# Gathers that add: expert rows scaled at the copy and summed by the DMA in a hybrid decoder step

## The chip, the cores and the metric

The kernel runs on one core of one Trainium2 chip. The metric is device time in microseconds. The runs are repeated executions; one further execution was recorded by the hardware profiler, and all rows come from that one.

## The reference

One decoder layer on a prompt of 512 tokens and on 8 sequences of 8 sampled tokens each (576 rows of 1024 in all): norm, input projection, three branches of attention and a pooling mixer, output projection, and then a mixture of experts. Only the last matters here:

```
h = x + concat(A, P) @ w_out
n = rmsnorm(h)
group = the best of 4 groups; its two best of 4 experts, with gates g1, g2
y = h + g1 * E_1(n) + g2 * E_2(n),   E_e(n) = (silu(n @ w_gate[e]) * (n @ w_up[e])) @ w_down[e]
```

All data are float32, D = 1024, the experts' inner width is 512, and there are 16 experts.

## The kernel before, in words

**Tokens.** The 576 rows are held as five tiles (`TILES`, `ROWS` = 128, 128, 128, 128, 64). The residual h lies in `xh[:, i, :]`, one tile after the other, and the result is made in place there.

**Jobs.** The expert rows are computed in 12 jobs (`NJ`) of 128 seats. A job has 96 seats of an expert of its own and 32 of a fourth expert that three jobs share (`experts_of`). Each token has two seats, one for each of its two experts; `job` and `row` hold which job and which seat. VectorE computes them after the router, and writes matrices `picks[n]` (one for each tile and choice) that have a 1 where a token sits in a row of a job. TensorE multiplies them with `tok_at`, which holds the token numbers by job, to get the list of tokens of each job (`idx`).

**Order of the products.** `product_order` lists gate, up and down products (m = 0, 1, 2) of the jobs. Three jobs go together; only the last three end with job 9 and 10 complete and then job 11's gate, up and down products one after the other. TensorE follows this list, and so do ScalarE (`gate_taken`: Silu of the gate product; `down_taken`: copies the down product's two halves out to `ytok` and issues their store to the table `expert_rows` in HBM) and VectorE (`hidden`: product of the two hidden halves; `hidden_taken`: copies their transposes). Weights come by SP's queue, issued as their slots come free.

**The sum at the end.** Rows of jobs 0 to 10 go through `expert_rows`. After the store of job 10, GpSimd issues ten gathers (indirect DMAs), two for each tile, into ten buffers `yb[i][k]` (L2660). VectorE's `gathered_rows(i)` (L2441) adds two of them to tile i with a multiply by the token's gate. Rows of job 11 are not stored: five matrices `spot[i]` (L2433), which hold each seat's gate where the seat belongs to a token of tile i, are multiplied with job 11's copied rows (L1577), and VectorE adds the result to `xh` (L2513), first the first halves of the five tiles, then the second ones. SP stores each half as it is ready (L937). Ten such matmul groups share seven PSUM banks (`FINAL`).

**What sets the order on VectorE.** In the loop over `order`, at the up product of job 11, VectorE runs the sums of tile 0 first and then the hidden product of job 11:

```
if m == 1 and order[n + 1][1] == j:
    gathered_rows(0)
    hidden(j)
    hidden_taken(j)
```

The sums of the other four tiles follow after the loop. The gate of a seat of the last job (`last_share`) is made by ten matmuls with one column each (L1520) and copied by VectorE (L2431). `link` makes VectorE wait for its own step before the next.

**When an expert is crowded.** If an expert has more than 96 tokens, a second part (`If(more)`) computes the rest. In the profiled execution nothing ran there.

Of the kernel before, what the change touches and what calls it, by code (L numbers as in the profile page):

```python
# [6 lines left out]
F32 = mybir.dt.float32  # L7
# [5 lines left out]
P = 128  # L13
D = 1024
# [83 lines left out]
def experts_of(j):  # L98

    g, m = j // TRIO, j % TRIO  # L100
    return (TRIO + 1) * g + m, (TRIO + 1) * g + TRIO
# [207 lines left out]
def hybrid_step(nc, a, out, scratch):  # L309

    with ExitStack() as ctx:
# [42 lines left out]
        def view(t, o, *shape):  # L354
            n = int(np.prod(shape))
            v = t[:, o:o + n]
            if len(shape) == 2:
                v = v.rearrange("p (a b) -> p a b", b=shape[1])
            if len(shape) == 3:
                v = v.rearrange("p (a b c) -> p a b c", b=shape[1], c=shape[2])  # L360
            return v
# [146 lines left out]
        pair16 = view(kTw, 96, 2, TILES * NE).rearrange("p k (i e) -> p k i e", e=NE)  # L508
        pos, ex = (view(kTw, 256 + i * 10, 2, TILES) for i in range(2))
        slot_f = view(kTw, 276, 2, TILES)  # L510
        last_hot = view(kTw, 300, 2, TILES)
        is_last = view(kTw, 310, 2, TILES)
        last_token, last_share = view(kTw, 320, 1), view(kTw, 321, 1)
        last_at = view(kTw, 322, TILES)
        over_f = view(kTw, 286, 2, TILES)
        in_fourth, base, late, job, row, beyond, which = (view(kTw, 330 + i * 10, 2, TILES) for i in range(7))
# [42 lines left out]
        over_idx = sb("over_idx", [P, 1], I32)  # L559
        passed = sb("passed", [1, 1], I32)  # L560

        at_last = [placed[e, m][0] for e in experts_of(NJ - 1) for m in range(3)]
        spare = [wslot[s] for s in range(8) if s not in at_last]
        yb = [[view(spare[i // 2], (i % 2 * 2 + k) * D, D) for k in range(2)] for i in range(4)] + [xg]
        spot = blocks(pflat[:, 8704:8960], 2) + blocks(KCT[:, 0:2 * P], 2) + blocks(VC[:, 0, :], 1)

        more_rows = expert_area(5 * 4096, D)
# [374 lines left out]
        def _(pe):  # L942
# [574 lines left out]

            pe.wait_ge(routed, routed_at("last_shares"))
            for n in range(2 * TILES):
                last = pe.matmul(BH[:, 0:1], picks[n], last_hot[:, n % 2, n // 2:n // 2 + 1], start=n == 0, stop=n == 2 * TILES - 1)  # L1520
            last.then_inc(last_full, 1)
            gathered_T(0)
            order = product_order()
# [42 lines left out]
                pe.wait_ge(o_y, 2 * NE * MORE)  # L1566


            pe.wait_ge(last_ready, TILES)
            for n in range(2 * TILES):  # L1570
                i, half = n % TILES, n // TILES
                if i == 0:
# [9 lines left out]
        def _(sc):  # L1582
# [211 lines left out]
            def down_taken(j):  # L1794

                if j >= 2:
                    sc.wait_ge(st_y[j % 2], j // 2 * 32)
                for half in range(2):
                    sc.wait_ge((down_half, product)[half], (j + 1, after(2, j))[half])
                    sc.activation(ytok[j % 2][:, half * 512:(half + 1) * 512], BY[half][:, :], ACT.Copy).then_inc(y_taken, 1)  # L1800
                    if j + 1 < NJ:
                        c = slice(half * 512, (half + 1) * 512)
                        sc.wait_ge(y_taken, j * 2 + half + 1)
                        sc.dma_start(scratch["y"].rearrange("(r j) d -> r j d", j=NJ - 1)[0:P, j, c], ytok[j % 2][:, c])\
                            .then_inc(st_y[j % 2], 16)

            more = crowded(sc)
            for m, j in product_order():
                if m == 0:
                    gate_taken(j)  # L1810
                if m == 2:
                    down_taken(j)
# [23 lines left out]
        def _(ve):  # L1836
# [542 lines left out]
            taken(ve, "idx_of_quads")  # L2379
            ve.sem_inc(routed, 1)  # L2380

            link(ve.tensor_scalar(is_last, job, NJ - 1.0, None, ALU.is_equal))
            ve.wait_ge(r_exp, 1)
            link(ve.tensor_reduce(r1[1], r4[1], X, ALU.add))
            link(ve.reciprocal(r1[2], r1[1]))
            link(ve.tensor_scalar(r1[3], r1[7], 1.0, None, ALU.add))
            link(ve.reciprocal(r1[5], r1[3]))
            link(ve.tensor_tensor(gates2[:, 0, :], r1[2], r1[5], ALU.mult))
            link(ve.tensor_tensor(gates2[:, 1, :], gates2[:, 0, :], r1[7], ALU.mult))

            link(ve.tensor_tensor(last_hot, gates2[:, :, :], is_last, ALU.mult))
            ve.sem_inc(routed, 1)

            BG, BU, BX, BH, BY = EXPERT_BANKS
# [33 lines left out]
            def last_spread():  # L2428

                ve.wait_ge(last_full, 1)  # L2430
                link(ve.tensor_copy(last_share, BH[:, 0:1]))  # L2431
                for i in range(TILES):
                    ve.tensor_scalar(spot[i], table["row"], last_at[:, i:i + 1], last_share, ALU.is_equal, ALU.mult)\  # L2433
                        .then_inc(last_ready, 1)

            def gathered_rows(i):

                n = ROWS[i]
                ve.wait_ge(y_ld[i], 32)
                for k in range(2):  # L2440
                    link(ve.scalar_tensor_tensor(xh[0:n, i, :], yb[i][k][0:n, :], gates1[0:n, k, i:i + 1], xh[0:n, i, :],  # L2441
                                                 ALU.mult, ALU.add))

            gathered(0)

# [2 lines left out]
            link(ve.scalar_tensor_tensor(slot_f, pos, float(NE), which, ALU.mult, ALU.add))  # L2448
            link(ve.tensor_copy(slot_i[:, :, :], slot_f))

            link(ve.scalar_tensor_tensor(over_f, row, NJ - 1.0, job, ALU.mult, ALU.add))
            link(ve.tensor_tensor(over_f, over_f, is_last, ALU.subtract))
            link(ve.tensor_scalar(row_i[:, 0], over_f, EARLY - 1.0, None, ALU.min))
            link(ve.tensor_scalar(over_f, slot_f, -float(FIRST), None, ALU.add))
            link(ve.tensor_scalar(row_i[:, 1], over_f, 0.0, None, ALU.max))
            link(ve.tensor_scalar(inside[:, :, :], over_f, 0.0, None, ALU.is_lt))
            ve.sem_inc(routed, 1)

            link(ve.tensor_tensor(gates1[:, :, :], gates2[:, :, :], inside[:, :, :], ALU.mult))
            link(ve.tensor_tensor(gates2[:, :, :], gates2[:, :, :], gates1[:, :, :], ALU.subtract))  # L2460
            link(ve.tensor_scalar(is_last, is_last, -1.0, 1.0, ALU.mult, ALU.add))
            link(ve.tensor_tensor(gates1[:, :, :], gates1[:, :, :], is_last, ALU.mult))
            link(ve.tensor_scalar(last_at, table["tile"], -1.0, last_token, ALU.mult, ALU.add))

            last_spread()
# [5 lines left out]
            for n, (m, j) in enumerate(order):  # L2471
                if n + 1 < len(order) and order[n + 1][0] == 2:
                    if m == 1 and order[n + 1][1] == j:
                        gathered_rows(0)
                        hidden(j)
                        hidden_taken(j)
                        continue
                    hidden_taken(order[n + 1][1])
                if m == 1:
                    hidden(j)  # L2480
                if m == 2 and j + TRIO < NJ:
                    turned_rows(j + TRIO)
            for i in range(1, TILES):
                gathered_rows(i)
            ve.sem_inc(early_added, 1)


            with ve.If(more):
                with ve.Fori(0, NE) as e:
                    with ve.Fori(0, MORE) as t:  # L2490
                        n = e * MORE + t
                        ve.wait_ge(o_x, n + 1)
                        ve.tensor_tensor(xgT[0][:, 4:8, :], BX[1][:, :].rearrange("p (k t) -> p k t", k=4), bc(g2_rows[:, 4:8], P), ALU.mult)\
                            .then_inc(o_xc, 1)
                        ve.wait_ge(o_gu, n + 1)
                        ve.wait_ge(o_sg, n + 1)
                        ve.tensor_tensor(sg[0], sg[0], BU[0][:, :], ALU.mult).then_inc(o_he, 1)
                        ve.wait_ge(o_ht, n + 1)
                        ve.tensor_copy(heT[0], BH[:, :].rearrange("p (k t) -> p k t", k=4)).then_inc(o_hc, 1)
                for i in range(TILES):  # L2500
                    m = ROWS[i]
                    ve.wait_ge(o_yl, 32 * (i + 1))
                    for k in range(2):
                        ve.scalar_tensor_tensor(xh[0:m, i, :], over_yb[k][0:m, :], gates2[0:m, k, i:i + 1], xh[0:m, i, :],
                                                ALU.mult, ALU.add).then_inc(o_add, 1)
                        ve.wait_ge(o_add, 2 * i + k + 1)


            for n in range(2 * TILES):
                i, half = n % TILES, n // TILES  # L2510
                x = xh[0:ROWS[i], i, half * 512:(half + 1) * 512]
                ve.wait_ge(last_full, n + 2)
                ve.tensor_tensor(x, bank[FINAL[n % 7]][0:ROWS[i], :], x, ALU.add).then_inc(y_ready, 1)  # L2513


        @block.gpsimd
        def _(po):
# [12 lines left out]
            for j in range(5):  # L2530
                po.dma_start(scratch["tokens"].rearrange("(p c) a -> p (c a)", p=P)[:, 16 * j:16 * j + 16], idx[:, 0:16])\
                    .then_inc(ld_zero, 16)
            po_pages, turns = {}, []

            def page_numbers(b):
# [118 lines left out]
            po.wait_ge(st_y[1], 32 * (NJ // 2 - 1))  # L2654
            po.wait_ge(product, after(2, NJ - 2))
            po.wait_ge(blocks_turned, QUADS * (NJ - BY_PE))
            for i in range(TILES):
                n = ROWS[i]
                for k in range(2):
                    po.indirect_dma_start(yb[i][k][0:n, :], None, scratch["y"], bass.IndirectOffsetOnAxis(row_i[0:n, 0, k, i:i + 1], 0))\  # L2660
                        .then_inc(y_ld[i], 16)


            with po.If(crowded(po)):
# [153 lines left out]
```

## Time and profile before

| | us |
|---|---|
| median of 3 runs | 727.58 |
| lowest and highest | 723.72, 727.69 |
| the profiled execution | 722.75 |
| its span, first to last instruction | 721.1 |
| TensorE busy | 689.0 (96%) |
| VectorE busy | 281.7 (39%) |
| ScalarE busy | 169.1 (23%) |
| GpSimd busy | 273.2 (38%) |

TensorE has matmuls under way in nearly all of the span. A busy share alone tells little of a stage: what a stage waits for is read from the chain of waits, and how fast its matmuls go from the granted clock, which is 1.00 (2.4 GHz) or 0.50 (1.2 GHz).

### The profile page before, as it was taken

Reading aid. Unit: us, or ns where it says so; the run is one execution under the profiler, and the core shown is the slowest. Engines: PE = TensorE matmul, PEld = TensorE weight load, DVE = VectorE, ACT = ScalarE, POOL = GpSimd, SP = SyncE. Lnnn points to the kernel's source line nnn. Section 1 sums busy time; section 2 is a strip of 40 time slices with the busy share of each in tenths; the row PEclk is TensorE's granted clock in tenths of the full one; section 3 lists DMA queues with packets and bytes.
Section 4 is the critical chain, followed back from the end, with each engine's and each line's share of the span. In section 5 each row is a group of like instructions: output and inputs, shape, how many; then the busy total and the mean of one; then the engine's idle time right before and its main releaser. Section 6 shows DMA issues by size and latency. Waiting matters only on the chain.

```text
span 721.1 us, 15001 instructions
## 1 busy us (share of the span) xinstructions
PE 689.0 (96%) x5740; PEld 345.0 (48%) x5740; DVE 281.7 (39%) x737; ACT 169.1 (23%) x358; POOL 273.2 (38%) x424
## 2 busy tenths in 40 slices
PE   6999999999979889998999999999999999999988
PEld 3555455874667556877555455333333332333322
DVE  1200036038668877877121165214202410430047
ACT  3100031137647563643022120001100100010100
POOL 2465246988488674873000003403400520200060
PEclk9999999999989999999999998999999999999999
DMA  9967605048940599989891165899999999999974
GB/s 296 272 173 246 191 11 116 10 146 225 229 118 3 157 299 311 303 265 268 303 426 77 58 249 197 300 387 399 410 413 423 420 421 408 425 425 411 404 264 146
DMA packets 88126, 191.18 MB, mean 265 GB/s; under 512 B 16486, under 2 KB 59894, under 8 KB 83565
## 3 DMA queue, kind: packets, MB, share of 16 engines
q1 hardware_dynamic: 70549, 150.10, 58.1%
q0 software_dynamic: 12640, 31.98, 14.1%
q10 hardware_dynamic: 4864, 8.13, 3.0%
q8 instruction: 46, 0.75, 0.4%
q14 instruction: 27, 0.22, 0.1%
HBM read 173.57 MB, written 16.70 MB: 264 GB/s over the span
## 4 chain that ended last, share of the span: by engine, by line
PE 58%; DVE 4%; DMA 1%; issue 1%; ACT 1%; POOL 0%; DVEq 0%; ACTq 0%; POOLq 0%
PE bank L1465 33%; PE bank L1359 8%; PE bank L1301 2%; PE bank L1577 1%; PE bank L1379 1%; PE bank L1204 1%; PE bank L1501 1%; PE bank L1350 1%; PE bank L1237 1%; PE bank L1207 1%; PE bank L1388 1%; DMA arena<-expert_rows,row_i 1%; DVE arena L2183 1%; DMA expert_rows<-proj 1%; PE bank L1196 1%
## 5 line engine op out<-in xcount | busy, mean ns | idle before, releaser
L1465 PE MATMUL bank<-arena,proj 128*32 128x512 f32 x1728 | 239.3, 600 | 0.8 <-issue 0.8
L1465 PEld LDWEIGHTS bank<-arena,proj 128*32 128x32 f32 x1728 | 67.0, 111 | 123.0 <-issue 122.5
L979 PE MATMUL bank<-arena,amT 128*128 128x454 f32 x256 | 102.0, 557 | 0.8 <-DVE amT L1855 0.8
L2649 POOL DMA_INDIRECT proj<-normed_rows,idx_of_quads x40 | 45.1, 1128 | 147.4 <-DVE proj L2410 129.3
L2547 POOL DMA_DIRECT2D arena<-in_cache_cmp_kv x128 | 68.6, 536 | 51.2 <-issue 43.4
L979 PEld LDWEIGHTS bank<-arena,amT 128*128 128x128 f32 x256 | 48.9, 194 | 49.7 <-issue 48.5
L1465 PE MATMUL bank<-amT,proj 128*32 128x512 f32 x288 | 70.1, 592 | 0.0
L2554 POOL DMA_DIRECT2D arena<-in_cache_slc_kv x96 | 56.8, 595 | 18.3 <-PE bank L996 6.3
L2419 DVE TENSOR_TENSOR proj<-proj,bank 128x512 f32<-128x512 f32 x12 | 8.3, 688 | 112.2 <-PE bank L1465 112.2
L2567 POOL COPY arena<-arena 128x268 f32<-128x268 f32 x64 | 37.8, 645 | 26.4 <-PE bank L976 18.8
L1465 PE MATMUL bank<-queries_and_bias,proj 128*32 128x512 f32 x288 | 42.7, 593 | 0.0
L2633 POOL COPY queries_of_sample<-mats 128x512 f32<-128x512 f32 x1 | 0.6, 608 | 92.1 <-PE bank L1379 92.1
L1653 ACT ACTIVATE arena<-arena,st 128x512 f32<-128x512 f32 (+3 forms) x48 | 26.6, 555 | 33.7 <-DVE st L2091 33.7
L2410 DVE STREAM_TRANSPOSE proj<-proj 128x256 f32<-128x256 f32 x40 | 22.5, 620 | 22.3 <-DMA proj<-normed_rows,idx_of_quads 22.3
L2660 POOL DMA_INDIRECT arena<-expert_rows,row_i x8 | 8.2, 1024 | 60.1 <-DMA expert_rows<-proj 58.0
L1359 PE MATMUL bank<-arena,amT 128*128 128x512 f32 x64 | 29.0, 595 | 0.0
L1800 ACT ACTIVATE queries_of_sample<-bank 128x512 f32<-128x512 f32 x12 | 7.2, 598 | 85.7 <-PE bank L1465 80.4
L1465 PEld LDWEIGHTS bank<-amT,proj 128*32 128x32 f32 x288 | 18.3, 110 | 18.7 <-issue 18.7
L1792 ACT ACTIVATE proj<-bank 128x512 f32<-128x512 f32 x12 | 7.2, 598 | 83.9 <-PE bank L1465 83.9
L2091 DVE CUSTOM_DVE_ANT_0 arena<-bank,queries_and_bias 128x512 f32<-128x512 f32 (+3 forms) x48 | 21.8, 488 | 12.6 <-PE bank L1136 11.6
L1800 ACT ACTIVATE proj<-bank 128x512 f32<-128x512 f32 x12 | 7.2, 597 | 79.8 <-PE bank L1465 67.8
L1465 PEld LDWEIGHTS bank<-queries_and_bias,proj 128*32 128x32 f32 x288 | 11.6, 110 | 27.9 <-issue 27.9
(401 smaller groups left out, 1032.2 us busy)
## 6 DMA issues: line engine op xcount, KB each, us to landing
arena<-in_w_down SPq DMA_DIRECT2D x14, 2048.0 KB, 19.2
arena<-in_w_gate SPq DMA_DIRECT2D x12, 2048.0 KB, 16.9
arena<-in_w_up SPq DMA_DIRECT2D x10, 2048.0 KB, 18.9
arena<-in_cache_cmp_kv POOLq DMA_DIRECT2D x128, 64.0 KB, 2.5
arena<-in_cache_cmp_kv SPq DMA_DIRECT2D x128, 64.0 KB, 2.2
queries_and_bias<-in_w_up SPq DMA_DIRECT2D x4, 2048.0 KB
amT<-in_w_gate SPq DMA_DIRECT2D x3, 2048.0 KB, 20.2
arena<-in_w_in SPq DMA_DIRECT2D x3, 1816.0 KB, 9.2
```

The lines of the kernel that those rows point to most:

```text
L979: last = pe.matmul(ps(("in", c, i))[0:n, 0:WC], xnT[:, k, i * P:i * P + n], w_in[c % 2][:, k, :], start=k == 0, stop=k == KC - 1)
L1301: pe.matmul(ps(name)[64 * s:64 * s + 64, 0:P], PT[:, k // 4, c0:c0 + 64], value_pages(2 * t + s, k // HALF_PAGES, k % HALF_PAGES), start=k ...
L1359: last = pe.matmul(ps(("h", i, half))[0:n, :], amT[:, k, i * P:i * P + n], out_matrix(k, half), start=k == 0, stop=k == KC - 1)
L1465: ins = pe.matmul(dst[part, :], rows[:, part], own if q < TRIO else shared, start=start, stop=stop)
L1653: sc.activation(z, z, ACT.Exp, bias=st[:, m:m + 1], scale=-1.0, accum_out=st[:, d:d + 1]).then_inc(p_e, 1)
L1800: sc.activation(ytok[j % 2][:, half * 512:(half + 1) * 512], BY[half][:, :], ACT.Copy).then_inc(y_taken, 1)
L2091: read(ve.tensor_tensor_reduce(pS[u % 4][:, k, 0:n], ps(("p_s", u, k))[:, 0:n], dist[:, SEQ - n:SEQ], -SLOPES[g + G * k], 3e38, ALU.add, A ...
L2410: ve.transpose(x[:, :, q * LANES:(q + 1) * LANES], xg[j % 2][:, q * QD:(q + 1) * QD].rearrange("p (i k) -> p k i", k=KC))\
L2547: po.dma_start(sides[:, b // 4, b % 4 * PAGES + k, :], src).then_inc(ld_last, 16)
L2554: po.dma_start(pages[b % 4][:, first:first + count, k, :], src)\
L2567: po.tensor_copy(chunk_out(r, d), chunk_in(d)).then_inc(regrouped, 1)
L2649: po.indirect_dma_start(xg[j % 2][:, q * QD:(q + 1) * QD], None, scratch["n2"].rearrange("n (a c) -> (n a) c", a=QUADS), bass.IndirectOffs ...
```

## The change

ScalarE multiplies each copied row by its seat's gate (`gate_of_seats`, one column for each job), made by the same ten matmuls with twelve columns instead of one. What the rows in `expert_rows` hold is then ready to be added. The ten gathers at the end go straight into `xh` and add there (`compute_op=ALU.add`): the five first ones, then the five second ones, each behind a wait for the first of its tile. Tokens whose row is not in the table gather row `EARLY` of it, which GpSimd fills with zeros at the start. `gathered_rows` and the buffers `yb` are gone, and the matrices `spot` hold ones. VectorE's last additions wait for a tile's two gathers.

```diff
-        last_hot = view(kTw, 300, 2, TILES)
-        is_last = view(kTw, 310, 2, TILES)
-        last_token, last_share = view(kTw, 320, 1), view(kTw, 321, 1)
+        last_token, gate_of_seats = view(kTw, 320, 1), view(kTw, 544, NJ)
+        not_last = view(kTw, 300, 2, TILES)
...
             for n in range(2 * TILES):
-                last = pe.matmul(BH[:, 0:1], picks[n], last_hot[:, n % 2, n // 2:n // 2 + 1], start=n == 0, stop=n == 2 * TILES - 1)
+                last = pe.matmul(BH[:, 0:NJ], picks[n], tok_at[:, n % 2, n // 2, :], start=n == 0, stop=n == 2 * TILES - 1)
...
-            pe.wait_ge(last_ready, TILES)
+            pe.wait_ge(last_ready, 1 + TILES)
...
-                    sc.activation(ytok[j % 2][:, half * 512:(half + 1) * 512], BY[half][:, :], ACT.Copy).then_inc(y_taken, 1)
+                    sc.activation(ytok[j % 2][:, half * 512:(half + 1) * 512], BY[half][:, :], ACT.Copy, scale=gate_of_seats[:, j:j + 1])\
+                        .then_inc(y_taken, 1)
...
             more = crowded(sc)
+            sc.wait_ge(last_ready, 1)
...
-            link(ve.tensor_scalar(is_last, job, NJ - 1.0, None, ALU.is_equal))
+            ve.tensor_tensor(tok_at, jobs, spread(job.rearrange("p k (i a) -> p k i a", a=1), 3, NJ), ALU.is_equal)
+            link(ve.tensor_scalar(not_last, job, NJ - 1.0, None, ALU.not_equal))
...
+            link(ve.tensor_tensor(r1[5], r1[5], table["valid"], ALU.mult))
...
-            link(ve.tensor_tensor(last_hot, gates2[:, :, :], is_last, ALU.mult))
+            for k in range(2):
+                last = ve.tensor_tensor(tok_at[:, k], tok_at[:, k], bc(gates2[:, k, :], NJ), ALU.mult)
+            link(last)
...
-                link(ve.tensor_copy(last_share, BH[:, 0:1]))
+                ve.tensor_copy(gate_of_seats, BH[:, 0:NJ]).then_inc(last_ready, 1)
                 for i in range(TILES):
-                    ve.tensor_scalar(spot[i], table["row"], last_at[:, i:i + 1], last_share, ALU.is_equal, ALU.mult)\
-                        .then_inc(last_ready, 1)
-
-            def gathered_rows(i):
-
-                n = ROWS[i]
-                ve.wait_ge(y_ld[i], 32)
-                for k in range(2):
-                    link(ve.scalar_tensor_tensor(xh[0:n, i, :], yb[i][k][0:n, :], gates1[0:n, k, i:i + 1], xh[0:n, i, :],
-                                                 ALU.mult, ALU.add))
+                    ve.tensor_scalar(spot[i], table["row"], last_at[:, i:i + 1], None, ALU.is_equal).then_inc(last_ready, 1)
...
-            link(ve.scalar_tensor_tensor(over_f, row, NJ - 1.0, job, ALU.mult, ALU.add))
-            link(ve.tensor_tensor(over_f, over_f, is_last, ALU.subtract))
-            link(ve.tensor_scalar(row_i[:, 0], over_f, EARLY - 1.0, None, ALU.min))
...
+            link(ve.scalar_tensor_tensor(over_f, row, NJ - 1.0, job, ALU.mult, ALU.add))
+            link(ve.tensor_tensor(not_last, not_last, inside[:, :, :], ALU.mult))
+            link(ve.scalar_tensor_tensor(over_f, over_f, -float(EARLY), not_last, ALU.add, ALU.mult))
+            link(ve.tensor_scalar(row_i[:, 0], over_f, float(EARLY), None, ALU.add))
...
-            link(ve.tensor_scalar(is_last, is_last, -1.0, 1.0, ALU.mult, ALU.add))
-            link(ve.tensor_tensor(gates1[:, :, :], gates1[:, :, :], is_last, ALU.mult))
...
                     if m == 1 and order[n + 1][1] == j:
-                        gathered_rows(0)
                         hidden(j)
...
-            for i in range(1, TILES):
-                gathered_rows(i)
-            ve.sem_inc(early_added, 1)
...
                 ve.wait_ge(last_full, n + 2)
+                ve.wait_ge(y_ld[i], 32)
                 ve.tensor_tensor(x, bank[FINAL[n % 7]][0:ROWS[i], :], x, ALU.add).then_inc(y_ready, 1)
...
+            po.dma_start(scratch["y"][EARLY:EARLY + 1, :].rearrange("a (p c) -> (a p) c", p=P), idx[:, 0:D // P].bitcast(F32)).then_inc(ld_zero, 16)
...
-            for i in range(TILES):
-                n = ROWS[i]
-                for k in range(2):
-                    po.indirect_dma_start(yb[i][k][0:n, :], None, scratch["y"], bass.IndirectOffsetOnAxis(row_i[0:n, 0, k, i:i + 1], 0))\
-                        .then_inc(y_ld[i], 16)
+            po.wait_ge(ld_zero, 16 * 6)
+            for k in range(2):
+                for i in range(TILES):
+                    n = ROWS[i]
+                    if k:
+                        po.wait_ge(y_ld[i], 16)
+                    po.indirect_dma_start(xh[0:n, i, :], None, scratch["y"], bass.IndirectOffsetOnAxis(row_i[0:n, 0, k, i:i + 1], 0),
+                                          compute_op=ALU.add).then_inc(y_ld[i], 16)
```

## Rows read from the trace of the kernel before

**Rows 1.** The page's first part: engine, busy us, share, instructions.

```profile
PE 689.0 (96%) x5740; PEld 345.0 (48%) x5740; DVE 281.7 (39%) x737; ACT 169.1 (23%) x358; POOL 273.2 (38%) x424
```

**Rows 2.** The chain of waits at the end: start us, us, what.

```profile
681.90 0.61 ACT proj L1800
...
682.53 4.65 DMA expert_rows<-proj
...
689.16 5.62 DMA arena<-expert_rows,row_i
...
694.80 1.30 DVE xh L2441
...
697.45 0.70 DVE proj L2419
...
699.68 8.73 PE bank L1465 x64
708.41 9.28 PE bank L1577 x20
...
717.71 0.68 DVE xh L2513
```

**Rows 3.** VectorE's timeline at the end: start us, us, what, idle before.

```profile
699.49 7.88 DVE L2441 SCALAR_TENSOR_TENSOR xh<-arena,gates,xh 128x1024 f32<-128x1024 f32 x6
...
710.72 3.08 DVE L2513 TENSOR_TENSOR xh<-bank,xh 128x512 f32<-128x512 f32 x5 [0.72 <-PE bank L1577]
```

**Rows 4.** TensorE's timeline, the last matmuls of job 11's up product.

```profile
694.95 0.60 PE L1465 MATMUL bank<-queries_and_bias,proj 128*32 128x512 f32 x3
```

**Rows 5.** Stretches: length, busy us by engine, granted clock, DMA share, GB/s.

```profile
695.60:699.65 4.05, 0.66 (x4) 0.42 (x5) 3.23 (x5) 0.00 (x0) 3.23 (x3) 1.00 1.00 383
699.65:703.10 3.45, 3.42 (x20) 0.95 (x24) 3.38 (x3) 0.00 (x0) 1.79 (x1) 0.51 1.03 340
663.80:670.80 7.00, 7.00 (x66) 1.97 (x66) 1.38 (x2) 0.00 (x0) 0.00 (x0) 1.00 1.05 431
337.00:339.25 2.25, 1.20 (x13) 1.00 (x10) 1.49 (x6) 0.78 (x3) 0.00 (x0) 1.00 1.05 257
431.80:436.90 5.10, 4.04 (x32) 3.74 (x32) 4.07 (x22) 0.31 (x2) 1.57 (x2) 0.99 0.07 11
436.90:440.75 3.85, 3.82 (x5) 1.05 (x4) 1.24 (x8) 1.28 (x1) 0.43 (x1) 0.57 0.78 257
...
560.00:680.00 120.00, 120.00 (x1108) 36.94 (x1104) 26.00 (x38) 11.36 (x19) 18.68 (x16) 1.00 1.02 419
```

**Rows 6.** DMA queues from 687 to 706 us: packets, MB, share; median us to landing.

```profile
q0 software_dynamic: 1312, 4.72, 74.6%
...
proj<-expert_rows,row_i POOLq DMA_INDIRECT x2, 5.9
```

**Rows 7.** GpSimd's timeline, near the start and at the end.

```profile
26.22 8.81 POOL L2547 DMA_DIRECT2D arena<-in_cache_cmp_kv  x15 [20.12 <-issue]
...
699.75 1.79 POOL L2660 DMA_INDIRECT proj<-expert_rows,row_i  x1 [0.30 <-issue]
```

**Rows 8.** ScalarE's groups by form: busy us, mean ns, idle before.

```profile
L1634 ACT ACTIVATE amT<-bank,cols 128x512 f32<-128x512 f32 x4 | 2.7, 687 | 10.7 <-PE bank L1029 10.7
```

**Rows 9.** The chain of waits in the routing.

```profile
432.17 2.39 PE bank L1428 x20
...
440.93 2.36 PE bank L1520 x20
```

**Rows 10.** VectorE's timeline in the routing.

```profile
431.02 0.28 DVE L2354 TENSOR_TENSOR proj<-small,kTw 128x120 f32<-128x120 f32 x1
...
438.21 0.17 DVE L2391 TENSOR_TENSOR kTw<-gates,kTw 128x10 f32<-128x10 f32 x1
...
449.22 0.16 DVE L2431 COPY kTw<-bank 128x1 f32<-128x1 f32 x1
```

**Rows 11.** ScalarE's timeline, the first Silu.

```profile
454.20 0.60 ACT L1792 ACTIVATE proj<-bank 128x512 f32<-128x512 f32 x1 [15.96 <-PE bank L1465]
```

More of the change, by code:

```diff
@@ L560, in hybrid_step @@
         passed = sb("passed", [1, 1], I32)
-        at_last = [placed[e, m][0] for e in experts_of(NJ - 1) for m in range(3)]
-        spare = [wslot[s] for s in range(8) if s not in at_last]
-        yb = [[view(spare[i // 2], (i % 2 * 2 + k) * D, D) for k in range(2)] for i in range(4)] + [xg]
         spot = blocks(pflat[:, 8704:8960], 2) + blocks(KCT[:, 0:2 * P], 2) + blocks(VC[:, 0, :], 1)
@@ L1803, in down_taken @@
                         sc.wait_ge(y_taken, j * 2 + half + 1)
-                        sc.dma_start(scratch["y"].rearrange("(r j) d -> r j d", j=NJ - 1)[0:P, j, c], ytok[j % 2][:, c])\
+                        sc.dma_start(scratch["y"][0:EARLY, :].rearrange("(r j) d -> r j d", j=NJ - 1)[0:P, j, c], ytok[j % 2][:, c])\
                             .then_inc(st_y[j % 2], 16)
             more = crowded(sc)
+            sc.wait_ge(last_ready, 1)
             for m, j in product_order():
@@ L2482, in _ @@
                     turned_rows(j + TRIO)
-            for i in range(1, TILES):
-                gathered_rows(i)
-            ve.sem_inc(early_added, 1)
             with ve.If(more):
+                for i in range(TILES):
+                    ve.wait_ge(y_ld[i], 32)
+                ve.sem_inc(early_added, 1)
                 with ve.Fori(0, NE) as e:
@@ L2512, in _ @@
                 ve.wait_ge(last_full, n + 2)
+                ve.wait_ge(y_ld[i], 32)
                 ve.tensor_tensor(x, bank[FINAL[n % 7]][0:ROWS[i], :], x, ALU.add).then_inc(y_ready, 1)
@@ L2656, in _ @@
             po.wait_ge(blocks_turned, QUADS * (NJ - BY_PE))
-            for i in range(TILES):
-                n = ROWS[i]
-                for k in range(2):
-                    po.indirect_dma_start(yb[i][k][0:n, :], None, scratch["y"], bass.IndirectOffsetOnAxis(row_i[0:n, 0, k, i:i + 1], 0))\
-                        .then_inc(y_ld[i], 16)
+            po.wait_ge(ld_zero, 16 * 6)
+            for k in range(2):
+                for i in range(TILES):
+                    n = ROWS[i]
[3 more added lines that the diff above has]
+                                          compute_op=ALU.add).then_inc(y_ld[i], 16)
             with po.If(crowded(po)):
@@ L2812 @@
                "tokens": nc.dram_tensor("token_of_slot", (NE * CAP, 1), I32).ap(),
-               "y": nc.dram_tensor("expert_rows", (EARLY, D), F32).ap(),
+               "y": nc.dram_tensor("expert_rows", (EARLY + 1, D), F32).ap(),
                "more_y": nc.dram_tensor("more_expert_rows", (NE * MORE * P, D), F32).ap()}
```

## The prediction

> **What bounds the kernel now.** I read the page's engine line first, then the chain of waits from its end backwards, then the timelines of the engines that it names, then stretches with the granted clock. The engine line says that TensorE is busy 96% of the span [rows 1], so only a wait that TensorE ends up in can matter. The chain shows one such wait near the end [rows 2]: ScalarE copies the second half of job 10's rows (681.90), the copy is stored, the first two gathers follow, the second of them lands at 694.78, VectorE adds two gathered rows to tile 0 (2.6 us from 694.80), and only then, at 697.45, comes the product of job 11's two hidden halves, which TensorE's last transposes and its last down product wait for. TensorE's up product of job 11 had ended at 694.95 + 0.60 = 695.55 [rows 4]. So the sums of tile 0 hold up the last down product; the other eight sums (699.49 on) run beside it and end at 710.0, and the final additions start at 710.72 [rows 3].
>
> The second thing to see is the clock [rows 5]. In the 4.05 us after the up product TensorE works 0.66 us; in the 3.45 us after that its granted clock is 0.51, the lower level (1.2 GHz). The last down product takes 8.73 us [rows 2], where the same 64 matmuls take 7.00 at full clock [rows 5]: 1.73 us lost.
>
> From 708.41 to the last addition TensorE is the bound: twenty matmuls in 9.28 us [rows 2]. The additions take 3.08 / 5 = 0.62 us each when nothing holds them [rows 3], and the span ends 3.4 us after the last one starts (717.71).
>
> **What goes away.** (a) Tile 0's sums no longer stand ahead of the last hidden product. It can start about 0.1 us after the up product, at 695.65 instead of 697.45: 1.80 us, all on the chain. (b) TensorE's thin stretch shrinks from 4.1 us to 4.1 - 1.8 = 2.3 us with the same 0.66 us of work. The nearest row with a hole in it, 2.25 us with 1.20 us busy, stays at 1.00 [rows 5]; against it, a stretch with 4.04 of 5.10 us busy in short matmuls is followed by one at 0.57 [rows 5]. I take the full clock: another 1.73 us. Price if not: that 1.73 us back. Were the gathers on time, the span would end at 721.1 - 1.80 - 1.73 = 717.6. The eight other sums were covered by the down product; taking them away is worth nothing.
>
> **What is added early, all covered.** Ahead of the matmuls that once picked the last job's shares VectorE gets a compare over 120 columns (0.28 us), one small product (0.17) and, for one product of ten columns, two of sixty (at most 0.28 more) [rows 10]: its end at 438.38 moves to 439.1 at most, and TensorE takes it up at 440.93 [rows 9]. Cover 1.8 us; uncovered it would cost at most 0.73. The twenty matmuls with 12 columns instead of 1 cost 0.03 us (2.39 against 2.36 [rows 9]). After the first gathered rows VectorE has one linked step less, so its copy of the seats' gates comes no later than 449.22 [rows 10]. ScalarE now waits for that copy, and all its Silus and copies stand behind the wait; the first Silu starts at 454.20 [rows 11], 5 us later. The zeroed row is one more DMA on GpSimd's queue, in a stretch where it then idles 20.12 us [rows 7]; its semaphore is long up when the gathers ask for it.
>
> **The scaled copies.** Plain 128x512 copies take 0.60 us (0.61 in the chain [rows 2]), with a scale per partition 0.69 [rows 8]: 0.09 us. Only the copy at 681.90 is on the chain, so the gathers start 0.1 us later. The other 23 lie beside TensorE.
>
> **The gathers, the term that decides.** Before: ten gathers, 4.72 MB, 74.6% of 16 engines over 19 us = 14.2 us of transfer [rows 6]. The last is issued at 699.75 [rows 7] and lands 5.9 us later [rows 6], at 705.65. So landing = 691.4 + transfer time. After: the same ten, five first ones, then five second ones, each of which GpSimd issues only when the first of its tile has landed. That wait is no loss: at 25.5 us of transfer (below) tile 0's first lands at 691.4 + 25.5 / 9 = 694.2 (nine full gathers' worth), when most of the first ones are still queued. Nothing is queued behind on GpSimd but the end. VectorE's final addition of tile i now waits for both; behind it stand all later additions, the stores that SP issues, and TensorE from its eighth matmul on (seven banks). The order is five first halves, then five second halves, so after tile 4's second gather six additions remain, and the span ends 5 x 0.62 + 3.4 = 6.5 us after that landing.
>
> No row shows a gather that adds. From below: the read of the destination costs nothing, 14.2 us; the landing is at 705.7, and TensorE's 717.6 stands. From above: three passes, one each for reading the row, reading the destination and writing, each at a gather's price, 42.6 us; no row excludes even more, none suggests it. Between: both reads at the rate at which weights stream (419 GB/s [rows 5]), 2 x 4.72 / 0.419 = 22.5 us; or the gather as it is plus one more read of its bytes at that rate, 14.2 + 11.3 = 25.5 us. I take 25.5, since it keeps what scattered rows cost here and adds the one thing that is new. Stores of the first halves of tiles 0 to 2 (0.79 MB) fall into the same time, 1.9 us more. Landing 691.4 + 0.1 + 25.5 + 1.9 = 718.9, end 725.4: 4.3 us later than before, and (a) and (b) are swallowed.
>
> The sum here has the addition cost one more read and no more. The Trainium skill ("Collectives: The Full Stack", "The bandwidth ceiling: the fold count and why AG ≠ RS ≠ AR") says of the adding step of a collective that it "needs two source reads", and gives half the rate of a copy. By that rule the gathers would take 28.4 us and the sum would be 7.2 us, the second rival's price; no run here shows it.
>
> **The sum and the level.** The profiled execution took 722.75 us (span 721.1), the median of the runs shown is 727.58, 4.8 above it, and they go from 723.72 to 727.69. So 722.75 + 4.3 = 727.1 at the level of the profile, 731.9 at that of the median; I say 729. One per cent (7.2 us) is about what a measurement of this kernel can tell from no change. Chance of this case (transfer between 19.6 and 28.4 us, change between -3.5 and +7.2): 0.43.
>
> **Rivals.**
> 1. The addition is hidden. The final additions are late only from a landing of 711.1 on, that is 19.6 us of transfer. Below that: -3.5 us, 719.2. For it: 5 us of slack over the plain gather. Against it: the plain gathers already fill the engines. 0.22.
> 2. The addition doubles or trebles a row's time in the DMA engines, and VectorE's final additions wait for it. Place: tile 4's second gather. Price: 28.4 us gives a landing at 721.8, an end at 728.3, +7.2 (730.0); 42.6 us gives +21.4 (744.2). It is slower than before from 23.1 us of transfer and stores on (landing 714.6), slower by 1% from 28.4 us of gathers on. For it: the 14.2 us are those of a transfer that only reads and writes, and the destination must now be read as well, in the same engines. Against it: reads and writes could overlap. 0.30.
> 3. The gathers are on time but the clock falls all the same: only 1.8 us, 721.0. 0.05.
>
> No case gives 7 us less; faster by over 1% has 0.05 for scatter of the level alone. Slower by over 1% is rival 2 and a little scatter, 0.32. Within 1%: 0.63. The range goes from 720 (rival 1, a little above the profile's level) to 740 (a transfer of 33 us at the level of the median, 38 at that of the profile); about 0.07 lies below it and 0.12 above.
>
> **What would show it.** (a): the last hidden product near 695.7, no sum ahead of it. (b): the clock at 1.00 after 698 and a down product of 7.0 us. Gathers: their queue's time, 14 us or 25 or 28 in all; the landing of the fifth second one; a wait of VectorE's final addition on a gather instead of on TensorE. Early part: TensorE's job 0 starts where it did. The prediction is wrong if the adding gathers cost what plain ones do, or over twice that, or if the kernel moves before 680 us.

## The result, and the profile after

The changed kernel is slower by about 0.4%: its median is 727.75 us against 725.18 us (twenty runs of each), ratio 1.0044 with a 95% interval of [1.0026, 1.0061], which is +3.2 us (1.9 to 4.4). The ratio leaves out one far slower run of the kernel before (745.02 us) and is not the quotient of the two medians. Forecast were +4.3 us, a change of less than 1%. The profiled execution took 728.09 us with a span of 726.4 us; that of before took 722.75 with 721.1.

These two spans lie 5.3 us apart, more than the medians, so I cut each at one event: the start of ScalarE's copy of job 10's second half, the first line of [rows 2]. Before, it starts at 681.90 and 39.2 us of span follow. After, it starts at 684.31 and 42.1 us follow. I call the stretch from there to the end of the span **the tail**; the change made it 2.9 us longer (forecast: 4.3, which is a tail of 43.5). The 2.4 us ahead of it come back below.

The chain of waits of the changed kernel, at the end (start us, us, what). It answers to [rows 2].

```profile
684.31 0.70 ACT proj L1796
685.03 4.54 DMA expert_rows<-proj
...
690.31 1.59 POOL xh L2655
...
695.90 9.92 DMA xh<-expert_rows,row_i
...
706.28 1.54 POOL xh L2655
...
708.12 11.42 DMA xh<-expert_rows,row_i
...
720.91 2.39 DVE xh L2504 x4
```

TensorE has left the end of the chain. It now runs through two gathers one after the other: the fourth first one lands at 705.82, which lets GpSimd issue the last two second ones, and the very last, issued at 708.12, lands at 719.54. The six additions that are left follow it. VectorE's timeline shows the same from the other side (start us, us, line, operation, idle before and what ended it; answers to [rows 3]):

```profile
698.12 0.69 DVE L2421 TENSOR_TENSOR proj<-proj,bank 128x512 f32<-128x512 f32 x1 [23.58 <-PE bank L1461]
...
709.66 0.69 DVE L2504 TENSOR_TENSOR xh<-bank,xh 128x512 f32<-128x512 f32 x1 [9.42 <-DMA xh<-expert_rows,row_i]
712.15 0.69 DVE L2504 TENSOR_TENSOR xh<-bank,xh 128x512 f32<-128x512 f32 x1 [1.79 <-PE bank L1573]
...
718.00 0.69 DVE L2504 TENSOR_TENSOR xh<-bank,xh 128x512 f32<-128x512 f32 x1 [2.59 <-DMA xh<-expert_rows,row_i]
719.63 3.67 DVE L2504 TENSOR_TENSOR xh<-bank,xh 64x512 f32<-64x512 f32 x6 [0.94 <-DMA xh<-expert_rows,row_i]
```

The ten sums are gone, and the hidden product of job 11 has nothing ahead of it. VectorE then idles, and the final additions (L2504) of the first halves are let go one by one, where before five ran freely behind the sums and the rest behind TensorE. The profile puts four of the five waits down to gathers and the one before 712.15 to TensorE; but TensorE's matmuls for that tile had ended by 709.33, so there too the gather is the likely releaser.

The stretches of the changed kernel around TensorE's thin spot, and the last down product (columns as in [rows 5]: length, busy us of PE, PEld, DVE, ACT, POOL, granted clock, DMA share, GB/s); then the down product in TensorE's timeline:

```profile
697.95:700.30 2.35, 0.68 (x8) 0.42 (x4) 1.38 (x2) 0.00 (x0) 2.04 (x2) 1.00 0.98 183
700.30:707.40 7.10, 7.06 (x65) 2.43 (x65) 0.00 (x0) 0.69 (x1) 4.92 (x4) 1.00 1.06 198
701.00:704.00 3.00, 3.00 (x32) 1.10 (x28) 0.00 (x0) 0.00 (x0) 2.15 (x3) 1.00 1.04 203
```

```profile
700.34 7.07 PE L1461 MATMUL bank<-arena,proj 128*32 128x512 f32 x64 [0.83 <-issue]
```

The thin spot shrank from 4.05 to 2.35 us, the clock stayed at 2.4 GHz, and the product took 7.07 us instead of 8.73. Read the last columns as well: the DMA engines are full (share 1.04) and move 203 GB/s.

The gathers' queue over 685 to 722 us (packets, MB, share of the 16 engines), and their median time to landing; they answer to [rows 6]:

```profile
q0 software_dynamic: 1312, 4.72, 67.9%
...
xh<-expert_rows,row_i POOLq DMA_INDIRECT x10, 10.0
```

That is 0.679 x 37 = 25.1 us of transfer for the bytes that took 14.2 us before. Of GpSimd's five second gathers (answers to [rows 7]) two wait for a first one, and not for long; the other three follow 0.30 us after the issue before them:

```profile
703.40 1.55 POOL L2655 DMA_INDIRECT xh<-expert_rows,row_i  x1 [0.55 <-DMA xh<-expert_rows,row_i]
706.28 1.54 POOL L2655 DMA_INDIRECT xh<-expert_rows,row_i  x1 [1.32 <-DMA xh<-expert_rows,row_i]
```

### The profile page after: what moved, and what is told of

Its sections match the earlier page's. It is cut to its first block, busy times and chain, and to the rows that moved or that the text cites. A ratio compares the mean times of both kernels' runs of the same rounds, so it can differ in the third digit from the quotient of the medians.

```text
span 726.4 us, 15002 instructions
## 1 busy us (share of the span) xinstructions
PE 688.4 (95%) x5740; PEld 346.1 (48%) x5740; DVE 269.1 (37%) x729; ACT 171.2 (24%) x358; POOL 277.0 (38%) x425
## 4 chain that ended last, share of the span: by engine, by line
PE 55%; DVE 4%; DMA 4%; issue 1%; ACT 1%; POOL 1%; DVEq 0%; POOLq 0%; ACTq 0%
PE bank L1461 32%; PE bank L1355 8%; DMA xh<-expert_rows,row_i 3%; PE bank L1297 2%; PE bank L1375 1%; PE bank L1200 1%; PE bank L1346 1%; PE bank L1497 1%; PE bank L1233 1%; POOL xh L2655 1%; PE bank L1203 1%; PE bank L1384 1%; DVE arena L2181 1%; PE bank L1175 1%; DMA expert_rows<-proj 1%
## 5 line engine op out<-in xcount | busy, mean ns | idle before, releaser
L2655 POOL DMA_INDIRECT xh<-expert_rows,row_i x10 | 15.2, 1522 | 62.0 <-DMA expert_rows<-proj 58.0
L1796 ACT ACTIVATE queries_of_sample<-bank,kTw 128x512 f32<-128x512 f32 x12 | 8.2, 687 | 81.9 <-PE bank L1461 75.7
L1796 ACT ACTIVATE proj<-bank,kTw 128x512 f32<-128x512 f32 x12 | 8.3, 688 | 79.3 <-PE bank L1461 67.3
L992 PE MATMUL bank<-xh,arena 64*64 64x134 f32 x512 | 18.9, 297 | 6.0 <-POOL xh L2559 5.1
```

The lines of the kernel that those rows point to most:

```text
L992: last = pe.matmul(ps(("cmp", r, par))[64 * g:64 * g + 64, 0:2 * SIDE], w_cmp[r][rows, d, :], chunks[r][d % RING][rows, g, :], start=d == ...
L2655: po.indirect_dma_start(xh[0:n, i, :], None, scratch["y"], bass.IndirectOffsetOnAxis(row_i[0:n, 0, k, i:i + 1], 0), compute_op=ALU.add).th ...
```

## The experiments

**The theory:** the end waits for the last of ten gathers, because an addition in the DMA makes the gathers' transfer about 1.7 times as long (14.2 to 25.1 us); without that, taking the sums away gives about 3.5 us in the tail. **The rivals:** something else that came with the change holds up the tail (the order of the gathers with its waits on GpSimd, the scaled copies, the zeroed row, the code in the routing); the 3.5 us were never to be had, or come from moving the sums and not from taking them away; or only the order of the final additions is at fault.

Tails are compared rather than spans alone, since the copy that starts them lies anywhere from 681.3 to 684.8 us in these profiles.

### Plain gathers in the changed kernel

Everything is kept, order and waits too, but the gathers overwrite. The residual and each token's first row are lost by this.

```diff
 po.indirect_dma_start(xh[0:n, i, :], None, scratch["y"], ...,
-                      compute_op=ALU.add).then_inc(y_ld[i], 16)
+                      ).then_inc(y_ld[i], 16)
```

> The changed kernel with plain gathers in the place of the adding ones (they overwrite the tile of xh, so the residual and the first expert row are lost); order, waits and all else as changed. Theory A (the addition itself is the cost: it makes the ten gathers take 25 us of the DMA engines instead of 14): the gathers' queue takes about 14 us, tile 4's second gather lands before VectorE's additions ask for it, and the end is TensorE's: from the copy of job 10's second half to the end of the span 35.8 us (39.2 before, 42.1 changed), so 3.4 us less than before, ratio about 0.995. Rival B (the new order is the cost: second gathers that wait for the first of their tile, and the late waits on VectorE): as late as the changed kernel, ratio about 1.004. Rival C (the hidden product's earlier start and the kept clock are worth nothing at the end): ratio 1.000.

Measured: 721.38 us, ratio to the kernel before 0.9964 [0.9941, 0.9988]; tail 719.6 - 683.80 = 35.8 us. The chain at the end, then the same stretch as above:

```profile
699.83 7.07 PE bank L1461 x64
706.91 9.28 PE bank L1573 x20
716.21 0.68 DVE xh L2504
```

```profile
701.00:704.00 3.00, 3.00 (x32) 1.10 (x28) 0.00 (x0) 0.41 (x1) 1.30 (x2) 1.00 1.03 406
```

The three us before that stretch, in the kernel with plain gathers and then in the changed one:

```profile
698.00:701.00 3.00, 1.82 (x16) 0.92 (x20) 0.98 (x2) 0.00 (x0) 1.73 (x3) 1.00 1.03 255
```

```profile
698.00:701.00 3.00, 1.31 (x12) 0.76 (x16) 1.38 (x2) 0.00 (x0) 2.69 (x2) 1.00 1.04 195
```

The queue over 685 to 722 us, with plain gathers:

```profile
q0 software_dynamic: 1312, 4.72, 39.7%
```

TensorE is back at the end. Dropping the addition alone takes 6.3 us off the tail (42.1 to 35.8) and brings the gathers from 25.1 to 0.397 x 37 = 14.7 us, with DMA engines as full, and 406 GB/s moved in that stretch instead of 203, though only 255 instead of 195 in the one before it. So the order, the waits, the scaled copies and the routing code do not hold up the tail by themselves. The plain gathers also take GpSimd 0.6 us less each to issue; that is not what the adding ones wait for, since the DMA engines are full all the while (share 1.04). And the 3.5 us of the removed sums were real: 39.2 - 35.8 = 3.4.

### The kernel before, with tile 0's sums moved behind the hidden product

```diff
                     if m == 1 and order[n + 1][1] == j:
-                        gathered_rows(0)
                         hidden(j)
...
-            for i in range(1, TILES):
+            for i in range(TILES):
                 gathered_rows(i)
```

> The kernel before with one thing changed: the two sums of tile 0 stand behind the last hidden product and its copy, ahead of the other eight sums. Theory A: the hidden product starts 1.8 us earlier and the clock stays at 1.00 (down product 7.0 us instead of 8.7), but ten sums of 1.28 us now run from about 697.8 to 710.6, and the additions start 0.7 us later, at 711.3, one every 0.62 us: the last starts at 716.9 instead of 717.7, so only 0.8 us of the 3.5 come out, ratio about 0.999; VectorE, not TensorE, is the last to wait. Rival C: the product starts earlier but the clock falls all the same and the end does not move: 1.000. Rival D (all of it is gained, since the additions were never short of VectorE): 0.995.

Measured: 724.18 us, ratio 1.001 [0.9989, 1.0032]; tail 722.4 - 683.51 = 38.9. VectorE's timeline at the end:

```profile
697.31 0.69 DVE L2419 TENSOR_TENSOR proj<-proj,bank 128x512 f32<-128x512 f32 x1 [23.58 <-PE bank L1465]
...
699.36 10.52 DVE L2441 SCALAR_TENSOR_TENSOR xh<-arena,gates,xh 128x1024 f32<-128x1024 f32 x8
709.91 2.59 DVE L2441 SCALAR_TENSOR_TENSOR xh<-proj,gates,xh 64x1024 f32<-64x1024 f32 x2
713.23 6.06 DVE L2512 TENSOR_TENSOR xh<-bank,xh 128x512 f32<-128x512 f32 x10 [0.72 <-PE bank L1577]
```

The hidden product goes early and the down product takes 7.07 us here too, but ten sums now stand between 699.36 and 712.50, and the final additions start at 713.23, 29.7 us after the copy, where in [rows 3] it was 28.8 (710.72 - 681.90). Of the 0.8 us that were expected to come out, 0.3 did (39.2 - 38.9). What the wait and the clock gave back is lost again on VectorE. The gain needs fewer sums, not sums elsewhere. This kernel has the old routing code and yet its tail starts at 683.51.

### Half the adding gathers

The five second gathers are left out, so each token's second row is missing.

```diff
-            for k in range(2):
+            for k in range(1):
                 for i in range(TILES):
...
-                ve.wait_ge(y_ld[i], 32)
+                ve.wait_ge(y_ld[i], 16)
```

> The changed kernel with only the five first adding gathers (each token's second expert row of jobs 0 to 10 is left out). Theory A: the DMA engines spend half of 25.1 us, 12.6 us, all lands by 705, the end is TensorE's: 35.8 us from the copy of job 10's second half, ratio about 0.995, the same as with ten plain gathers. Rival B: the same, since no second gather waits. Rival C: 1.000.

Measured: 721.73 us, ratio 0.9957 [0.9933, 0.9981]; tail 719.9 - 684.08 = 35.8. The stretch and the queue:

```profile
701.00:704.00 3.00, 3.00 (x33) 1.10 (x29) 0.00 (x0) 0.13 (x1) 0.00 (x0) 1.00 1.04 202
```

```profile
q0 software_dynamic: 656, 2.36, 34.5%
```

Five adding gathers take 0.345 x 37 = 12.8 us, half of 25.1 and less than ten plain ones (14.7), and the tail is the one that TensorE sets. The addition is no fixed price that the end has to pay: 12.8 us of adding gathers cost the tail nothing, 25.1 us cost it 6.3. This run does not tell the transfers from the waits between gathers, which are gone here too; the plain gathers, which keep the waits, do.

### A third pass

Five more adding gathers, the first rows once more (so they are counted twice); a single execution.

```diff
-            for k in range(2):
+            for r, k in enumerate((0, 1, 0)):
...
-                    if k:
-                        po.wait_ge(y_ld[i], 16)
+                    if r:
+                        po.wait_ge(y_ld[i], 16 * r)
...
-                ve.wait_ge(y_ld[i], 32)
+                ve.wait_ge(y_ld[i], 48)
```

> The changed kernel with five more adding gathers (the first ones once more, each behind the second of its tile; those rows are counted twice). Theory A (transfer time of adding gathers sets the end one for one): the gathers' queue takes 37.6 us instead of 25.1, and the end comes 12.5 us later, 54.6 us after the copy of job 10's second half. Rival B (the end is set by the latency of a chain of waits, first landing and then second): one more latency of about 10 us from issue to landing for each tile, some of it overlapped, 5 to 10 us later.

Measured: 737.82 us; tail 736.2 - 681.72 = 54.5. The chain at the end, and the queue over 685 to 736 us:

```profile
681.72 0.70 ACT proj L1796
...
703.27 11.73 DMA xh<-expert_rows,row_i
715.26 1.54 POOL xh L2655
...
717.10 12.16 DMA xh<-expert_rows,row_i
...
730.64 2.39 DVE xh L2504 x4
```

```profile
q0 software_dynamic: 1968, 7.08, 73.5%
```

Fifteen gathers take 0.735 x 51 = 37.5 us: 12.8, 25.1 and 37.5 for one, two and three passes. The tail grows by 12.4 us with the third pass, all of it, since there is no slack left, and more than the 5 to 10 us of rival B. This copy starts at 681.72, with the new routing code in the kernel.

### Additions ordered by tile

In the changed kernel the final products, additions and stores go tile by tile (both halves of tile 0, then of tile 1, ...), so that only two additions, not six, wait for tile 4. The line shown stands in TensorE's and in VectorE's loop; SP's stores change in the same way.

```diff
-                i, half = n % TILES, n // TILES
+                i, half = n // 2, n % 2
```

> The changed kernel with another order of the final matmuls, additions and stores: both halves of tile 0, then both of tile 1, and so on; gathers as changed. Theory A (the DMA engines are full until tile 4's second gather has landed, and stores that fall into that time push it back): two additions instead of six stand behind the last landing, 2.5 us less, but the stores of tiles 0 to 3 that can now go before it are 2.1 MB instead of 0.8 or so, up to 3.1 us more of the engines' time; from the copy of job 10's second half the last landing moves from 35.2 us to 36 to 38.3, the end from 42.1 us to 40 to 42. Rival B (stores find room beside the adding gathers): the landing stays at 35.2 us and the end comes at 39.6, 2.5 us less than changed, as early as before.

Measured: 727.75 us against 724.91, ratio 1.0042 [1.0018, 1.0067]; tail 722.7 - 681.26 = 41.4. Chain and VectorE's last additions:

```profile
706.33 11.12 DMA xh<-expert_rows,row_i
```

```profile
717.54 1.28 DVE L2504 TENSOR_TENSOR xh<-bank,xh 64x512 f32<-64x512 f32 x2 [0.35 <-DMA xh<-expert_rows,row_i]
```

The stores' queue from 706 us to the last landing (719.54 in the changed kernel, 717.45 here), first the changed kernel, then this one:

```profile
q1 hardware_dynamic: 420, 0.77, 15.6%
```

```profile
q1 hardware_dynamic: 565, 1.04, 24.7%
```

Four additions fewer stand behind the landing, but the landing itself comes 36.2 us after the copy (717.45 - 681.26) instead of 35.2. Not 2.1 MB of stores went out ahead of it, as expected, but 1.04 instead of 0.77: most of them are issued too late for it. They take 0.247 x 11.45 = 2.8 us of the engines instead of 0.156 x 13.54 = 2.1, which is most of that 1.0 us. What is left behind the landing shrinks from 6.9 to 5.2 us, so the tail gains 0.7 by profile, and the ratio is that of the changed kernel: the order is not at fault.

### Adding gathers for two tiles, sums for three

Tiles 0 to 2 are gathered plainly, as before, and summed by VectorE (six plain additions, the rows being scaled already); tiles 3 and 4 get adding gathers.

```diff
...
+            for i in range(3):
+                ve.wait_ge(y_ld[i], 32)
+                for k in range(2):
+                    link(ve.tensor_tensor(xh[:, i, :], yb[i][k], xh[:, i, :], ALU.add))
...
-            for k in range(2):
-                for i in range(TILES):
+            for i, k in ((3, 0), (4, 0), (0, 0), (0, 1), (1, 0), (1, 1), (2, 0), (2, 1), (3, 1), (4, 1)):
...
+                if i < 3:
+                    po.indirect_dma_start(yb[i][k], None, scratch["y"], at).then_inc(y_ld[i], 16)
+                    continue
...
```

> The changed kernel with adding gathers for tiles 3 and 4 alone (first ones issued first, second ones last); tiles 0 to 2 by plain gathers into buffers and six sums on VectorE behind the last hidden product. Theory A: 6 plain gathers at 1.58 us and 3 full adding ones at 2.79 us are 17.9 us of transfer, tile 4 lands near 709.4 on the scale of the trace before, ahead of the 711.1 from which it would be late; six sums end near 708; the end is TensorE's: 35.8 us from the copy of job 10's second half, 3.4 us less than before, ratio about 0.995. Rival B: the second gathers of tiles 3 and 4 come as late as in the changed kernel: ratio 1.00 to 1.004. Rival C: 1.000.

Measured: 721.81 us, ratio 0.9961 [0.9935, 0.9987]; tail 722.0 - 684.68 = 37.3, 1.5 more than expected. VectorE's timeline:

```profile
703.24 5.08 DVE L2481 TENSOR_TENSOR xh<-arena,xh 128x1024 f32<-128x1024 f32 x4 [2.64 <-DMA arena<-expert_rows,row_i]
709.59 2.48 DVE L2481 TENSOR_TENSOR xh<-arena,xh 128x1024 f32<-128x1024 f32 x2 [1.27 <-DMA arena<-expert_rows,row_i]
712.78 6.06 DVE L2512 TENSOR_TENSOR xh<-bank,xh 128x512 f32<-128x512 f32 x10 [0.70 <-PE bank L1576]
```

The mixture works, but the two adding gathers at the head of the queue make the plain rows late; the sums end at 712.07 and hold up the final additions.

### The same mixture, plain rows first

```diff
-            for i, k in ((3, 0), (4, 0), (0, 0), (0, 1), (1, 0), (1, 1), (2, 0), (2, 1), (3, 1), (4, 1)):
+            for i, k in ((0, 0), (0, 1), (1, 0), (1, 1), (3, 0), (4, 0), (2, 0), (2, 1), (3, 1), (4, 1)):
```

> The mix of plain and adding gathers with another order of issue: the plain pairs of tiles 0 and 1 first, then the first adding ones of tiles 3 and 4, then tile 2's plain pair, then the second adding ones. In the mix before it, tile 0's sums began 18.6 us and the last of tile 2's ended 27.4 us after the copy of job 10's second half, and VectorE's additions started at 28.1 where TensorE alone would have them at 24.2; with additions every 0.62 us instead of TensorE's 0.86 they are in time up to 26.8. Theory A: tile 0 and 1 are there when VectorE is free, tile 2 lands near 23, six sums end at 26, the additions start by 26.7 and the end is TensorE's again: 35.8 us after the copy instead of 37.3, ratio to before about 0.995. Rival (the wait of the second adding gathers comes too late now): tile 4 lands after 29.3 and the end comes 1 to 2 us later, as in the mix before it: 0.996 to 0.998.

Measured: 722.58 us against 724.91, ratio 0.9978 [0.9957, 0.9999]; tail 720.8 - 684.80 = 36.0.

```profile
708.21 2.48 DVE L2481 TENSOR_TENSOR xh<-arena,xh 128x1024 f32<-128x1024 f32 x2 [2.56 <-DMA arena<-expert_rows,row_i]
711.39 5.51 DVE L2512 TENSOR_TENSOR xh<-bank,xh 128x512 f32<-128x512 f32 x9 [0.70 <-DVE xh L2481]
717.22 0.68 DVE L2512 TENSOR_TENSOR xh<-bank,xh 64x512 f32<-64x512 f32 x1 [0.31 <-PE bank L1576]
```

The sums end at 710.69, the additions catch up with TensorE by the last one, and TensorE sets the end again: within 0.2 us of the tail without any addition (36.0 against 35.8). The ratio, 0.9978, gained less than the 0.995 that was expected. Both mixtures are faster than the kernel before and than the changed one, by 0.2 to 0.4% and, by the quotient of the two ratios to the kernel before, by 0.7 to 0.8%. Their intervals overlap; only the tails (37.3 and 36.0) speak for the second order, one profile of each.

## Why the prediction was right

**The removed sums (a)** were right: the hidden product starts 0.14 us after the up product (698.12 against 697.98), with no sum ahead. **The clock (b)** was right: 1.00, and the down product took 7.07 us in all eight profiles without sums ahead of that hidden product (the changed kernel and the seven experiments), against 8.73 in [rows 2], the one profile with those sums. With the gathers out of the way, (a) and (b) gave 3.4 us of tail; the working had 3.5.

**The gathers** were the deciding term and were right in kind and size: 25.5 us chosen, 25.1 measured, and the last second gather's landing releases the additions. "The gather as it is plus one more read of its bytes" is borne out as a sum. That the added time is such a read, or goes at 419 GB/s, is not shown: the queue's record has the same 4.72 MB with and without the addition. With the engines full, the rate is 203 GB/s against 406 without the addition in one stretch of three us, and 195 against 255 in the stretch before it. The adding gathers keep to 188 to 213 GB/s from 695 to 713 us, the plain ones do not keep 406. So the ten gathers together grew by 25.1 / 14.7 = 1.7 and not by 2, and the second rival's price (28.4 us, +7.2) was too high. What slows the plain gathers outside that one stretch was not tried. The Trainium skill ("Collectives: The Full Stack", "The bandwidth ceiling: the fold count and why AG ≠ RS ≠ AR") says of the adding step of a collective that it "needs two source reads" and gives it half the rate of a copy; this trace agrees in the one stretch, 203 against 406, and not over the whole. The first rival falls by the same 25.1 us, past the 19.6 up to which an addition would have been hidden, and the third by the clock.

**The start and the stores.** Forecast landing after the copy: 9.5 + 0.1 + 25.5 + 1.9 = 37.0 us. Measured: 719.54 - 684.31 = 35.2. The gathers account for 0.4 of the difference. The stores do not: they took 2.1 us of the engines' time ahead of the landing (see the order by tile), near the 1.9 of the forecast. The term that was too large is the 9.5 us. It is all of the time from the copy to the landing that the gathers' transfers did not fill in the trace before, gaps included, and the forecast took it over unchanged. After, 35.2 - 25.1 - 2.1 = 8.0 us are left of it. From the copy to the landing all queues together fill 73.7% of the engines' time before and 86.0% after, which leaves 6.2 and 4.9 us. Whether that is fewer gaps or more overlap of packets (full stretches have shares above 1) is not shown, and these are differences of single profiles.

**After the landing** 726.4 - 719.54 = 6.9 us were left; forecast 6.5. The terms together: -1.8 of landing, +0.4 behind it, so 42.1 instead of 43.5.

**The early part** was right in what it says of the end and missed one wait. By the forecast's own sign it would be wrong "if the kernel moves before 680 us", and the profiled copy did come 2.4 us later. That shift is there long before the changed code. A group of 64 matmuls that stands behind a wait near 330 us, in TensorE's timeline of the changed kernel and then of the kernel before:

```profile
333.11 3.71 PE L1297 MATMUL bank<-arena,proj 128*64 128x128 f32 x64 [0.42 <-DVE proj L2218]
```

```profile
330.69 3.71 PE L1301 MATMUL bank<-arena,proj 128*64 128x128 f32 x64 [0.43 <-DVE proj L2220]
```

The group of twenty matmuls for the seats' gates, in the chain of the changed kernel and then in that of the kernel with additions ordered by tile, which differs only behind all expert products:

```profile
443.35 2.37 PE bank L1516 x20
```

```profile
440.30 2.37 PE bank L1516 x20
```

Before it starts at 440.93 [rows 9]. From the 64 matmuls to this group it is 110.24 us both before and after, so the new code of the routing cost nothing here; from the group to the copy it is 240.96 us after and 240.97 before, and 240.9 to 241.2 in all nine profiles. Ahead of 330 us the change has only the zeroed row. The kernel with additions ordered by tile has that row too and starts the group early; the kernel before with tile 0's sums moved has old code and starts it late, at 442.55. So the 2.4 us are not put down to the change. What sets them is open. Over 240 to 260 us the granted clock was 0.91 in the changed kernel and in the kernel with tile 0's sums moved, and 1.00 in the other seven profiles. But four of those seven (plain gathers, half the gathers, both mixtures) have a late copy all the same; over 400 to 440 us they have 0.85 to 0.95, where the rest have 0.96 to 0.99. What lowers the clock in one stretch or the other was not tried.

The missed wait is ScalarE's table of Silu. Before, it was loaded while the engine idled, at 436.95; after, with the new wait in the code, it is loaded only when the first gate product is there:

```profile
456.66 1.28 ACT L1788 ACT_TABLE_LOAD   x1 [17.74 <-PE bank L1461]
457.96 0.60 ACT L1788 ACTIVATE proj<-bank 128x512 f32<-128x512 f32 x1
```

So the first Silu comes 1.3 us after its operand is ready, a step that the forecast had not counted. The new wait alone does not explain it, since VectorE's copy of the seats' gates had ended at 451.53; why the loading waits for the product is not shown. It lies beside TensorE: the kernel with plain gathers has it as well and is faster than the one before.

**The level.** Forecast were 727.1 at the profile's level and 731.9 at the median's, and the 729 said was a choice between the two. The median of before, with more runs, turned out at 725.18. That 729 lies only 1.3 us above the measured 727.75 is partly luck; the change itself was forecast at +4.3 us and measured at +3.2.

## What to carry to other kernels

An addition in the DMA is not free where the queue's end is awaited: estimate its transfer (here the transfer as it is plus one more read of its bytes came within 0.4 us) and compare what it adds with the slack between the last landing and the first instruction that needs it (here 5 us of slack against 11 us of added transfer). Work taken off an engine that is on the path in one place only should be moved only as far as the slack carries; two of five tiles in the DMA, plain rows first in the queue, kept the gain by the tail of one profile (36.0 against 35.8), and part of it by the runs (0.9978 against 0.9964). When profiles differ ahead of the changed place, cut them at one event and compare the rest.

## What was not expected of the hardware

GpSimd takes 1.55 us to issue an adding gather of 128 rows and 0.95 us for the same gather without it; the row below is the first issue in the kernel with plain gathers. Ten of them make 6 us more of GpSimd's time, though the DMA engines, full, were the bound here.

```profile
689.82 0.95 POOL L2655 DMA_INDIRECT xh<-expert_rows,row_i  x1 [58.02 <-DMA expert_rows<-proj]
```

The time from issue to landing of a gather in the full queue rose to a median of 10.0 us, from 6.5 us in the kernel with plain gathers.
